# A ring of four buffers, a block of its own and one guard per extra tile at the end of an MoE block

## The diff under test

The tail moves into a block of its own behind the expert block, with four buffers instead of eight for the loaded rows and for the sums; tile t + 4 is loaded after the store of tile t was issued. The semaphore by which GpSimd let the loads go is gone, as the block's end stands in its place. In `extra`, the condition around the loop becomes a guard around each tile inside it.

```diff
-        YG_OFF = [R_A + 8192 * i for i in range(NT)]
-        YS_OFF = [R_A + 65536 + 4096 * i for i in range(4)] + [R_S + 4096 * i for i in range(4)]
-        y_g = [place(f"y_g{i}", o, [P, 2, D]) for i, o in enumerate(YG_OFF)]
-        y_sum = [place(f"y_sum{i}", o, [P, D]) for i, o in enumerate(YS_OFF)]
+        NY = 4
+        y_g = [place(f"y_g{i}", R_A + 8192 * i, [P, 2, D]) for i in range(NY)]
+        y_sum = [place(f"y_sum{i}", R_A + 32768 + 4096 * i, [P, D]) for i in range(NY)]
...
                 n_extra = eng.snap(eng.value_load(meta_i[0:1, XT:XT + 1], min_val=0, max_val=XT))
-                with eng.If(n_extra > MORE):
-                    with eng.Fori(MORE // 2, XT // 2) as i:
-                        for u in range(2):
+                with eng.Fori(MORE // 2, XT // 2) as i:
+                    for u in range(2):
+                        with eng.If(i * 2 + u < n_extra):
                             one(i, u)
...
-                sp.wait_ge(S["moe_stored"], 1)
-                for t in range(NT):
-                    sp.dma_start(y_g[t][:, :, :], y_rows[2 * t * P:2 * (t + 1) * P, :].rearrange("(p j) d -> p j d", j=2))\
-                        .then_inc(S[f"yg_loaded{t}"], 16)
-                for t in range(NT):
-                    sp.wait_ge(S["o_done"], t + 1)
-                    sp.dma_start(out[0, t * P:(t + 1) * P, :], y_sum[t][:, :]).then_inc(S["o_stored"], 16)
-                sp.wait_ge(S["o_stored"], 16 * NT)
...
-                pool.sem_inc(S["moe_stored"], 1)
-                for t in range(NT):
-                    inverse_root(pool, 7, t, S["ysum_sq"], t + 1)
...
+
+        with nc.Block() as block:
+            @block.gpsimd
+            def _(pool):
+                for t in range(NT):
+                    inverse_root(pool, 7, t, S["ysum_sq"], t + 1)
+
+            @block.scalar
+            def _(act):
+                def scaled(t):
+                    act.wait_ge(S[f"yg_loaded{t % NY}"], 16 * (t // NY + 1))
+                    if t >= NY:
+                        act.wait_ge(S[f"o_stored{t % NY}"], 16 * (t // NY))
+                    act.activation(y_sum[t % NY][:, :], y_g[t % NY][:, 0, :], ACT.Copy, scale=wts[:, 0, t:t + 1])\
+                        .then_inc(S["ya_scaled"], 1)
+
...
+            @block.sync
+            def _(sp):
+                def load(t):
+                    if t >= NY:
+                        sp.wait_ge(S["ysum_done"], t - NY + 1)
+                    sp.dma_start(y_g[t % NY][:, :, :], y_rows[2 * t * P:2 * (t + 1) * P, :].rearrange("(p j) d -> p j d", j=2))\
+                        .then_inc(S[f"yg_loaded{t % NY}"], 16)
+
+                for t in range(NY):
+                    load(t)
+                for t in range(NT):
+                    sp.wait_ge(S["o_done"], t + 1)
+                    sp.dma_start(out[0, t * P:(t + 1) * P, :], y_sum[t % NY][:, :]).then_inc(S[f"o_stored{t % NY}"], 16)
+                    if t + NY < NT:
+                        load(t + NY)
+                for u in range(NY):
+                    sp.wait_ge(S[f"o_stored{u}"], 16 * NT // NY)
```

More of the change, by code:

```diff
@@ L272, in hybrid_block @@
             ye_stored1 v_gu0 v_gu1 v_dn0 v_dn1 v_xg0 v_xg1 v_idx v_tx v_txa v_txd v_gud v_silu v_hid v_th v_thr gathers_begun
-            idx_step xg_loaded0 xg_loaded1 ya_scaled ysum_done ysum_sq o_scaled o_done o_stored yg_loaded0 yg_loaded1 yg_loaded2
-            yg_loaded3 yg_loaded4 yg_loaded5 yg_loaded6 yg_loaded7 moe_stored dst_step v_stored v_down v_ya v_yd""".split()
+            idx_step xg_loaded0 xg_loaded1 ya_scaled ysum_done ysum_sq o_scaled o_done o_stored0 o_stored1 o_stored2 o_stored3
+            yg_loaded0 yg_loaded1 yg_loaded2 yg_loaded3 dst_step v_stored v_down v_ya v_yd""".split()
         EARLY = """x_loaded0 x_loaded1 win_x_loaded win_rest_loaded ada_loaded0 ada_loaded1 ada_loaded2 ada_row_loaded
@@ L278, in hybrid_block @@
             consts_read kpe_step kpe_spread cn_done cT_done cT_read rope_step kn_done kn_act kn_dve qn_done qn_act qn_dve
-            kpeT_done kpe_act kpe_dve kpe_copied pad_zeroed qpe_done qpeT_done qpe_act qpe_dve v_done v_read w_up_loaded trig_done c_sq_done angle_done""".split()
+            kpeT_done kpe_act kpe_dve kpe_copied pad_zeroed qpe_done qpeT_done qpe_act qpe_dve v_done v_read""".split()
         S.update({new: S[old] for new, old in zip(LATE, EARLY, strict=False)})
@@ L1826, in _ @@
                 extra(act, one)
[L1828 to L1841, removed]
             @block.vector
@@ L1901, in _ @@
                 extra(dve, one)
+        with nc.Block() as block:
[11 more added lines that the diff above has]
+                        .then_inc(S["ya_scaled"], 1)
+                scaled(0)
+                for t in range(NT):
+                    if t + 1 < NT:
+                        scaled(t + 1)
+                    act.wait_ge(S["ysum_done"], t + 1)
+                    if t:
+                        act.wait_ge(S["ysum_sq"], t)
+                    act.activation(junk[:, :], y_sum[t % NY][:, :], ACT.Square, scale=D ** -0.5,
+                                   accum_out=stat[:, 7, t:t + 1]).then_inc(S["ysum_sq"], 1)
+            @block.vector
+            def _(dve):
                 def summed(t):
                     dve.wait_ge(S["ya_scaled"], t + 1)
-                    dve.scalar_tensor_tensor(y_sum[t][:, :], y_g[t][:, 1, :], wts[:, 1, t:t + 1],
-                                             y_sum[t][:, :], ALU.mult, ALU.add).then_inc(S["ysum_done"], 1)
+                    dve.scalar_tensor_tensor(y_sum[t % NY][:, :], y_g[t % NY][:, 1, :], wts[:, 1, t:t + 1],
+                                             y_sum[t % NY][:, :], ALU.mult, ALU.add).then_inc(S["ysum_done"], 1)
                 summed(0)
@@ L1911, in _ @@
                         summed(t + 1)
-                    y = y_sum[t][:, :]
+                    y = y_sum[t % NY][:, :]
                     dve.wait_ge(S["rstd_done"], 5 * NT + t + 1)
```

## The program it belongs to

```python
# 32 experts of inner width 256, top 2 of 32 for each token, weights w
hid = silu(t @ w_gate[e]) * (t @ w_up[e])
out = sum over the token's two experts of w * (hid @ w_down[e])
# after it
x += g2 * rms_norm(out, post_norm_ffn)
```

## Baseline

| | us |
|---|---|
| time, median of 3 runs | 1245.94 (1245.4 to 1246.25) |
| profiled execution, its own time | 1245.4 |
| span of the profile | 1243.5 |
| PE busy | 1044.5 (84%) |
| DVE busy | 509.8 (41%) |
| ACT busy | 264.6 (21%) |
| POOL busy | 212.3 (17%) |

### Its profile

One profiled execution on the slowest core, in us unless ns is written; L12 is line 12 of the kernel. 1 busy time (PEld: TensorE's weight loads), 2 busy tenths in 40 slices (PEclk: granted clock), 3 DMA queues, 4 the chain that ended last, 5 costly groups with the idle time before them and its releaser, 6 DMA issues. The chain is left out here.

```text
span 1243.5 us, 11621 instructions
## 1 busy us (share of the span) xinstructions
PE 1044.5 (84%) x4008; PEld 584.5 (47%) x4008; DVE 509.8 (41%) x825; ACT 264.6 (21%) x589; POOL 212.3 (17%) x324
## 2 busy tenths in 40 slices
PE   1499999996989999687699994399999999999930
PEld 1444444443455666586445553145545454544510
DVE  4543447344656555588143335411112111211228
ACT  1420001213444344233022211011111111111123
POOL 5100001123200000045211000111221222122115
PEclk9989999997989999898699995599999999999975
DMA  9663332000000000300411216248887888898446
GB/s 335 258 260 135 135 135 42 1 1 0 1 1 1 1 1 1 136 1 1 140 40 63 68 51 263 85 155 328 321 312 295 321 312 324 327 345 317 180 163 257
DMA packets 46355, 190.05 MB, mean 153 GB/s; under 512 B 17314, under 2 KB 18402, under 8 KB 29026
## 3 DMA queue, kind: packets, MB, share of 16 engines
q1 hardware_dynamic: 34596, 166.80, 35.7%
q0 software_dynamic: 10672, 18.45, 4.2%
q10 hardware_dynamic: 1040, 4.19, 0.9%
HBM read 182.07 MB, written 26.21 MB: 167 GB/s over the span
## 5 line engine op out<-in xcount | busy, mean ns | idle before, releaser
L1704 PE MATMUL PS<-w_gu,xg_T 128*128 128x512 f32 x544 | 241.5, 597 | 1.1 <-ACT xg_T L1778 1.1
L1704 PEld LDWEIGHTS PS<-w_gu,xg_T 128*128 128x128 f32 x544 | 101.8, 192 | 116.9 <-issue 115.2
L1715 PE MATMUL PS<-w_dn,hid_T 128*128 128x512 f32 x272 | 122.5, 593 | 0.9 <-DVE hid_T L1853 0.9
L1333 PE MATMUL PS<-w_out_sb,cat_T 128*128 128x512 f32 x256 | 113.5, 602 | 2.8 <-ACT cat_T L1389 2.8
L662 PE MATMUL PS<-hT,w_in_sb 128*128 128x512 f32 x256 | 110.7, 594 | 0.0
L1850 DVE TENSOR_TENSOR hid<-PS,hid_s 128x256 f32<-128x256 f32 x34 | 14.5, 425 | 224.2 <-ACT hid_s L1781 224.2
L350 POOL TENSOR_SCALAR rstd<-stat 128x1 f32<-128x1 f32 (+1 forms) x48 | 21.7, 452 | 406.9 <-ACT junk L457 204.8
L980 PE MATMUL PS<-kT,qT 96*128 96x512 f32 (+4 forms) x192 | 77.7, 515 | 3.0 <-ACT qT L771 3.0
L1333 PEld LDWEIGHTS PS<-w_out_sb,cat_T 128*128 128x128 f32 x256 | 48.7, 193 | 61.9 <-issue 58.4
L662 PEld LDWEIGHTS PS<-hT,w_in_sb 128*128 128x128 f32 x256 | 48.9, 191 | 61.0 <-issue 61.0
L865 DVE TENSOR_REDUCE row_max<-PS 128x1 f32<-128x1024 f32 (+7 forms) x64 | 48.3, 754 | 64.9 <-PE PS L982 64.8
(11 more groups left out here) (312 smaller groups left out, 1429.7 us busy)
## 6 DMA issues: line engine op xcount, KB each, us to landing
w_gu<-in_w_gate_dram SPq DMA_DIRECT2D x34, 1024.0 KB, 4.9
w_gu<-in_w_up_dram SPq DMA_DIRECT2D x34, 1024.0 KB, 7.5
w_dn<-in_w_down_dram SPq DMA_DIRECT2D x34, 1024.0 KB, 10.6
ada_later<-in_ada_w_dram SPq DMA_DIRECT2D x16, 1024.0 KB, 4.8
ada_first<-in_ada_w_dram SPq DMA_DIRECT2D x8, 1024.0 KB, 12.8
y_g<-y_rows SPq DMA_DIRECT2D x8, 1024.0 KB, 12.3
x_in<-in_x_dram SPq DMA_DIRECT2D x8, 512.0 KB, 3.6
w_in_sb<-in_w_in_dram ACTq DMA_DIRECT2D x1, 4096.0 KB, 13.2
```

The source lines that it names most:

```text
L1333: last = pe.matmul(BANK[2 + t % 2 * 2 + j], cat_T[t % 2][:, k, :], w_out_sb[:, k, j * HALF:(j + 1) * HALF], start=(k == 0), stop=(k == KC ...
L1704: last = pe.matmul(BANK[bank], xg_T[b][:, k, :], w_gu[r][:, :, k, :], start=(k == 0), stop=(k == KC - 1))
L1715: last = pe.matmul(BANK[5 + j], hid_T[b][:, k, :], w_dn[r][:, k, j * HALF:(j + 1) * HALF], start=(k == 0), stop=(k == FC - 1))
```

## Expected

The prediction took the path from the expert stage's last scatter to the last store as the bound. Guards 4.9, block boundary 0.6 and ring 3 us sum to 8.5 us more, so 1254.5 us, range 1249.5 to 1263.0.

## On the chip

Change in run time: +1.2%.

The changed kernel takes 1260.48 us (median of 4 runs, 1260.16 to 1261.45) against 1245.75 us: 14.7 us or 1.2% longer, ratio 1.0119 with an interval of 1.0102 to 1.0137. The forecast was 1254.5 us with a range of 1249.5 to 1263.0. The profiled execution of the changed kernel is a short one, 1257.34 us with a span of 1255.6 us, since its last scatter (by which GpSimd sends a tile's rows to DRAM) went out 2.3 us earlier than in the trace of before. Such shifts upstream are not the change's: in five traces of kernels that are alike up to there, this scatter goes out anywhere from 1192.6 to 1196.3 us.

What follows compares the result with a forecast made beforehand.

Steps and rivals of the forecast that it cites:

- The ring of four: In the tail, tile 4's load goes out behind the first store, 1.8 us late, and again at tile 7: about 3 us.
- the path runs over GpSimd: After the last scatter lands, GpSimd reads the tile count and skips the extra loop, then SyncE issues the first load.
- The guards: In the extra loop, one skip becomes seven passes with two guards each, 0.35 us per guard: 4.9 us added.
- the block boundary: Ahead of the tail, waiting for the new block's start adds 0.6 us, judged by an earlier boundary.
- No change at all: Guards of 0.1 us and loads within VectorE's sum slack add only 1.4 + 0.6 us, 1247.9 us; chance of same 0.07.

## Looking back

### Why the forecast had the direction right and the sum too small

The kernel became 14.7 us slower (1245.75 to 1260.48 us). The main cause lies between the last scatter and the first load of the tail, where 11.3 us were added in the traces: 5.9 us for a loop of guards that skips everything, and 5.6 us for a drain of GpSimd that the new block boundary puts on the path. The ring of four buffers added the other 3.4 us, in the tail.

- That the path runs over GpSimd, from the last scatter's landing through the skipped extra loop to SyncE's first load, was right. All that the change added there reached the end.
- The guards were put at 14 x 0.35 = 4.9 us. They took 5.9 us on GpSimd, 0.82 us for a pass of two guards and the loop's branch. With the single condition put back the kernel took 1253.58 us, 6.9 us less, and this stretch in the trace was 5.4 us shorter. The size was a little low, and that it came so near was luck: the estimate lay between two rows of 0.51 and 0.19 us that were taken for the count and the branch, but both belong to the reading of the count, and the branch's own row lasted 0.05 us. The rows of one pass add up to only 0.24 us, so most of a pass lies between its rows.
- The step that failed is the block boundary, put at 0.6 us after an earlier boundary of the same program. It cost 5.6 us of drain and 0.25 us to the first load, of which about 0.5 us replaces the old semaphore's way. At the earlier boundary GpSimd had issued no DMA in its block and was done 39 us before. At this one 68 indirect DMAs lay behind it. The drain took 5.63 us behind 68, 4.96 behind 60, 0.72 behind 8 and 0.64 behind 7. With the tail put back into the expert block the kernel took 1254.07 us, 6.4 us less; with the drain of the first 60 DMAs paid earlier, where GpSimd had time, it took 1255.06 us, 1.0080 times the old kernel's time in the same session instead of 1.0119.
- The sign of it stood in the trace of before: its last drain on GpSimd lasted 6.26 us, of which the last operation was 0.6. It ended 0.1 us ahead of SyncE's own drain, so it cost nothing there. The change did not make this wait; it moved it from a place where a store hid it to one where every engine stood behind it.
- The ring of four was put at 3 us, since tile 4's load goes out only after the first store. That was right in mechanism: the tail grew by 3.4 us, ScalarE waited for the loads of tiles 4 to 7, and with eight buffers put back the kernel took 1256.52 us and the tail 40.0 us, against 40.5 in the old kernel. The sum came out by luck. The delay was put at 1.8 us for tile 4's load and once more at tile 7; tile 4's load came after 5.75 us, much as forecast, and the residual of tile 3, which stands behind it on ScalarE, was not late. Tile 5's took 8.70 us, and the residual of tile 4, which stands behind that one, was 2.8 us late at once; by the last tile it was 3.4. The waits for the four loads sum to 11.8 us, but ScalarE's waits for VectorE fell from 10.9 to 2.8 us at the same time.
- No change at all, by guards of 0.1 us and loads within the slack, was given 0.07: both conditions failed, with 0.41 us for a guard and four late loads.

In the traces the parts sum to 11.3 + 3.4 = 14.7 us, less 0.2 at the end. The three kernels with one part undone (the guards, the ring, the boundary) gained 6.9 + 4.0 + 6.4 = 17.3 us by their medians, but 5.4 + 3.9 + 5.8 = 15.1 us in the stretches of their traces. Most of the difference must then lie upstream, where the issue of the last scatter varies by 3.7 us between traces of kernels that are alike up to there; for the medians this is not shown.

Left open is what the drain does for each DMA. That it goes by the DMA, and not by what one moves, is borne out by the program's first block, where GpSimd issues 17 plain DMAs of 0.5 to 512 KB: its drain ends 1.45 us after its last operation, 0.08 to 0.09 us for each as well.

### What to carry to other kernels

This block boundary cost what its slowest engine needed to get through it. Before putting one on the critical path, look at each engine's drain row at the ends of the blocks that are there, at the last one too, where a wait can hide beside the final store. On GpSimd, ask how many of its DMAs lie behind its last drain. If a boundary must stand there, an earlier drain at a quiet moment can take the bill: here it brought the kernel from 1.0119 to 1.0080 times the old one's time. Right behind a scatter that had just gone out such a drain took 11.8 us, and the kernel came to 1.0130. And a loop of conditions that all fail is not free: one condition around it showed as a branch row of 0.05 us here, the guards inside it took 5.9 us.

### What the runs showed of the hardware

GpSimd's drain took 0.08 us for every DMA that it had issued since its drain before: 5.63 us for 68 indirect ones, 0.72 for 8, and 1.45 us behind the last operation for 17 plain ones. Right behind a scatter it took 11.8 us for 61; that it waits for a DMA in flight is the likeliest reading. The Trainium skill (VectorE: DVE Perf Modes, section on the DRAIN you can't avoid) tells of drains of about 12 ns on all five engines, from the preamble and postamble of a program. The drains here stand at the end of a block inside the program: the rows of the other four engines, 7 to 17 ns, are of that size, GpSimd's of 5,628 ns is not.

A guard that skips took 0.41 us on GpSimd with its share of the loop (5.9 us for 14), though its branch row lasts 45 ns; on TensorE's queue the branch row lasts 208 ns. The Trainium skill (Advanced Engine Details and Errata, Control Flow Timing) puts a compare-and-branch at about 108 ns, between the two rows; an estimate by that page alone, 21 x 0.108 = 2.3 us for 14 guards and 7 loop branches, would be less than half of the 5.9 us measured.
